# The start of a two-block transformer: another order of turning, splitting and squaring x

## The edit

ScalarE makes h_hi straight from the PSUM banks. VectorE copies a pair in halves: the odd chunk, then h_lo of the pair, then the even chunk (`taken` now counts chunks). Both squares and their sums stand behind the splits of both pairs of a half. In group 0 the first tile's matmuls go in two sweeps, all with h_hi, then all with h_lo. The vectors' rows are turned ahead of the fourth tile instead of the third. The split of weight tile 1 comes before the squares, and that of tile 2 behind them; tile 3's stands ahead of the squares of pairs 2 and 3.

```diff
@@ -91,7 +91,8 @@
 COLUMNS = dict(pe_side=1, step=1)
 TWO_NORMS = dict(pe_side=2, act_side=2, rstd_ready=5)
 PROLOGUE = dict(pe_side=1, step=1)
-TAKE_X = dict(pe_side=1, taken=1)
+TURN_X = dict(pe_side=1)
+FIRST_LO = dict(taken=2, part_lo=1)
 ROWS = dict(pe_side=2, step=3)
 WARM, WARM_BETWEEN = 6, 2
@@ -319,10 +320,14 @@
     for half in range(2):
         pairs = (2 * half, 2 * half + 1)
         for p in pairs:
-            do("take_x", TAKE_X, p)
+            do("turn_x", TURN_X, p)
+            do("first_hi", dict(part_hi=1), gain("norm_mix_g"), p)
+            do("first_lo", FIRST_LO, gain("norm_mix_g"), p)
+        do("first_tiles", {}, 2 * half + 1, 1)
         for p in pairs:
-            do("prep", prep_counts(p, 1), gain("norm_mix_g"), p, 1, True, in_banks=True, reuse=half == 1)
-            do("first_tiles", {}, p + 1, 1 if p < 3 else 0)
+            do("first_squares", dict(squared=1), p)
+            do("first_sum", dict(step=2 if p else 1), p)
+        do("first_tiles", {}, 2, 1 - half)
     summed = b.count["step"]
     do("rows", ROWS)
@@ -815,7 +820,7 @@
                 if first_group and j == 1:
                     turn_pair(2)
                     turn_pair(3)
-                if first_group and j == 2:
+                if first_group and j == 3:
                     turn_rows()
                 if early and j == 2:
@@ -875,18 +880,20 @@
                     for i in range(TB):
                         last = pe.transpose(ps[:, 4 - base, i * P:(i + 1) * P], rstd[:, i * P:(i + 1) * P], ident[:, :])
                     last.then_inc(pe_side, 1)
-                if fresh:
+                if fresh and not (first_group and j == 0):
 
                     pe.wait_ge(part_lo, b.at("part_lo", j + 1 - tiles - since))
                 slot, _v = loaded_at(b, j)
                 if first_group and j == 0:
 
                     pe.wait_ge(tile_hi, 1)
-                    for a in range(2):
-                        for n in range(4):
-                            for m, mov in enumerate((r_hi, r_lo)):
+                    for ready, mov in ((part_hi, r_hi), (part_lo, r_lo)):
+
+                        pe.wait_ge(ready, 1)
+                        for a in range(2):
+                            for n in range(4):
                                 pe.matmul(ps[:, banks[n], :], w_hi[:, slot, a, n * P:(n + 1) * P], mov[:, a, :],
-                                          start=a == 0 and m == 0, stop=False)
+                                          start=a == 0 and mov is r_hi, stop=False)
 
                     pe.wait_ge(tile_lo, 1)
@@ -932,6 +939,7 @@
             if p >= 2:
 
                 pe.wait_ge(part_lo, p - 1)
+                pe.wait_ge(taken, 2 * (p - 1))
             for c in (2 * p, 2 * p + 1):
                 for i in range(TB):
@@ -943,7 +951,7 @@
             pe.wait_ge(gain_in, 16)
             pe.transpose(ps[:, 2, 0:FIRST_ROWS], vrow[0:FIRST_ROWS, 0, :], ident[0:FIRST_ROWS, 0:FIRST_ROWS]).then_inc(pe_side, 1)
 
-        def take_x(p):
+        def turn_x(p):
             if p < 2:
                 turn_pair(p)
@@ -951,6 +959,7 @@
         def turn_rows():
 
             pe.wait_ge(part_lo, 4)
+            pe.wait_ge(taken, 8)
             pe.wait_ge(rows_in, ROWS_IN)
             for r in range(4):
@@ -1405,7 +1414,27 @@
                                           scale=column(w + DC * (k + m) + c))
                 last.then_inc(diag_hi, 1)
 
-        def prep(gain, first, n, split, squares=True, whole=False, last=False, twice=None, in_banks=False, reuse=False):
+        def first_hi(gain, p):
+
+            act.wait_ge(pe_side, p + 2)
+            for a in range(2):
+                c = 2 * p + a
+                if a:
+
+                    act.wait_ge(taken, c)
+                last = act.activation(h_hi[:, c, :], ps[:, 4 + c % 4, :], ACT.Copy, scale=column(gain + c))
+            last.then_inc(part_hi, 1)
+
+        def first_squares(p):
+
+            act.wait_ge(taken, 2 * p + 2)
+            if p >= 2:
+
+                act.wait_ge(step, 2 * p - 2)
+            a = 2 * (p % 2)
+            act.activation(t[:, a:a + 2, :], x[:, 2 * p:2 * p + 2, :], ACT.Square).then_inc(squared, 1)
+
+        def prep(gain, first, n, split, squares=True, whole=False, last=False, twice=None):
@@ -1419,16 +1448,11 @@
                 if not whole:
 
                     act.wait_ge(psum_read, b.at("psum_read", m + 1 - n))
-                if in_banks:
-                    act.wait_ge(taken, p + 1)
                 if split:
                     for c in (2 * p, 2 * p + 1):
                         last = act.activation(h_hi[:, c, :], x[:, c, :], ACT.Copy, scale=column(gain + c))
                     last.then_inc(part_hi, 1)
                 if squares:
-                    if reuse:
-
-                        act.wait_ge(step, b.at("step", -2))
                     if m >= 2:
@@ -1823,9 +1847,16 @@
             dve.wait_ge(pe_side, 1)
             dve.tensor_copy(vec[:, 0:FIRST_ROWS], ps[:, 2, 0:FIRST_ROWS]).then_inc(step, 1)
 
-        def take_x(p):
-            dve.wait_ge(pe_side, b.at("pe_side", 1))
-            dve.tensor_copy(x[:, 2 * p:2 * p + 2, :], ps[:, 4 + 2 * (p % 2):6 + 2 * (p % 2), :]).then_inc(taken, 1)
+        def first_lo(gain, p):
+            dve.wait_ge(pe_side, p + 2)
+            dve.tensor_copy(x[:, 2 * p + 1, :], ps[:, 5 + 2 * (p % 2), :]).then_inc(taken, 1)
+            dve.wait_ge(part_hi, p + 1)
+            lo_of_h(gain, p, True).then_inc(part_lo, 1)
+            dve.tensor_copy(x[:, 2 * p, :], ps[:, 4 + 2 * (p % 2), :]).then_inc(taken, 1)
+
+        def first_sum(p):
+            dve.wait_ge(squared, p + 1)
+            take(p, 2 * (p % 2), 0)
 
         def rows_out():
@@ -1889,7 +1920,7 @@
                     dve.wait_ge(psum_read, b.at("psum_read", m + 1 - n))
                 if split:
                     dve.wait_ge(part_hi, b.at("part_hi", m + 1))
-                    lo_of_h(gain, p, in_banks).then_inc(part_lo, 1)
+                    lo_of_h(gain, p).then_inc(part_lo, 1)
                 if squares:
                     dve.wait_ge(squared, b.at("squared", m + 1))
```

More of the change, by code:

```diff
@@ L1214, in output @@
             turn(TB - 1, 1)
-        schedule(b, dict(prologue=prologue, take_x=take_x, group=group, kv=kv, conv_pe=conv_pe,
+        schedule(b, dict(prologue=prologue, turn_x=turn_x, group=group, kv=kv, conv_pe=conv_pe,
                          ln_centred=ln_centred, ln_sum=ln_sum, gates=gates, attend=attend, output=output))
@@ L1660, in output @@
                 act.activation(xnat[:, i, S:2 * S], ps[:, 2 * i + 1, :], ACT.Copy, scale=small[:, 4 + i:5 + i]).then_inc(gated, 1)
-        schedule(b, dict(prologue=prologue, rows=rows, group=group, kv=kv, split_next=split_next, mem_rows=mem_rows, mem_turn=mem_turn, prep=prep,
+        schedule(b, dict(prologue=prologue, first_hi=first_hi, first_squares=first_squares, rows=rows, group=group, kv=kv, split_next=split_next, mem_rows=mem_rows, mem_turn=mem_turn, prep=prep,
                          first_tiles=split_tiles, prep_all=prep_all, tables_out=tables_out, skew=skew, diag_hi_first=diag_hi_first, ln_sum=ln_sum, keys_out=keys_out_dma, keys_back=keys_back_dma, conv_pe=conv_pe,
@@ L2140, in output @@
                 dve.tensor_scalar(xnat[:, i, 0:S], ps[:, 2 * i, :], small[:, 4 + i:5 + i], None, ALU.mult).then_inc(t_ready, 1)
-        schedule(b, dict(prologue=prologue, take_x=take_x, rows=rows_out, group=group, kv=kv, mem_turn=mem_turn, prep=prep, prep_all=prep_all,
+        schedule(b, dict(prologue=prologue, first_lo=first_lo, first_sum=first_sum, rows=rows_out, group=group, kv=kv, mem_turn=mem_turn, prep=prep, prep_all=prep_all,
                          mem_rows=mem_rows, conv=conv_taps, conv_pe=conv_pe, ln_centred=ln_centred,
```

## The program it belongs to

```python
def rmsnorm(x, g):
    xf = x.astype(jnp.float32)
    y = xf * lax.rsqrt(jnp.mean(xf * xf, axis=-1, keepdims=True) + RMS_EPS)
    return (y * g.astype(jnp.float32)).astype(x.dtype)

def conformer_conv(h, w_pw1, b_pw1, w_dw, b_dw, ln_g, ln_b, w_pw2, b_pw2):
    u = h @ w_pw1 + b_pw1                      # 1024 -> 2048
    a, gate = jnp.split(u, 2, axis=-1)
    u = a * jax.nn.sigmoid(gate)
    u = lax.conv_general_dilated(u, w_dw, ...) + b_dw     # 31 taps, each channel alone
    u = jax.nn.silu(layernorm(u, ln_g, ln_b))
    return u @ w_pw2 + b_pw2

def first_block(x, mem, ...):
    for l in range(2):
        ...
        h = rmsnorm(x, norm_mix_g[l])
        x = x + conformer_conv(h, ...)         # layer 0; forgetting attention in layer 1
        h = rmsnorm(x, norm_mem_g[l])
        mem_n = rmsnorm(mem, norm_memsrc_g[l])
        x = x + memory_cross_attention(h, mem_n, ...)
        x = x + sqrelu_mlp(rmsnorm(x, norm_ff_g[l]), ...)
    return rmsnorm(x, final_norm_g)
# second_block: short convolution, gated MLP, dilated attention, gated MLP
```

## The kernel as it stood

| what | before |
|---|---|
| median of 3 runs | 2670.77 us (2669.98 to 2671.12) |
| the profiled execution, its time | 2670.74 us |
| its span in the trace | 2668.9 us |
| mean granted clock of TensorE | 0.993 |
| PE busy | 2634.1 us (99%) |
| PEld busy | 2183.5 us (82%) |
| POOL busy | 1256.8 us (47%) |
| DVE busy | 1020.6 us (38%) |
| ACT busy | 939.0 us (35%) |
| chain that ended last | PE 96%, DVE 1%, ACT 1% |

### One profiled run, no edit

How to read it: one execution, slowest core, us unless ns; L and a number is a source line. 1 busy time by engine, 2 the same in 40 slices (tenths; PEclk the granted TensorE clock), 3 DMA queues, 4 the chain that set the end, 5 groups by cost and what they waited for, 6 DMA issues and landing times.

```text
span 2668.9 us, 31663 instructions
## 1 busy us (share of the span) xinstructions
PE 2634.1 (99%) x12431; PEld 2183.5 (82%) x12431; DVE 1020.6 (38%) x1350; ACT 939.0 (35%) x1301; POOL 1256.8 (47%) x620
## 2 busy tenths in 40 slices
PE   8999999999999999999999999999999999999998
PEld 6887888888888788888888888888888878888887
DVE  6985434122144464341222563311114245421212
ACT  4444443222233473432222413322224246322223
POOL 3654534444444584444443444444444468444442
PEclk9999999999999999999999999999999999999999
DMA  5452513322332214132222332233333322333331
GB/s 164 127 174 64 187 50 108 98 95 95 101 97 87 80 49 166 59 99 96 95 96 93 99 99 95 87 107 95 98 95 94 95 80 69 98 97 101 95 95 56
DMA packets 171439, 262.44 MB, mean 98 GB/s; under 512 B 16418, under 2 KB 80346, under 8 KB 170282
## 3 DMA queue, kind: packets, MB, share of 16 engines
q1 hardware_dynamic: 161018, 236.34, 27.9%
q10 hardware_dynamic: 10288, 24.26, 2.6%
HBM read 254.17 MB, written 11.61 MB: 100 GB/s over the span
## 4 chain that ended last, share of the span: by engine, by line
PE 96%; DVE 1%; ACT 1%; POOL 0%; issue 0%; DMA 0%; ACTq 0%; SPq 0%; DVEq 0%
PE ps L911 84%; PE ps L1152 2%; PE ps L994 2%; PE ps L1009 2%; PE ps L1110 1%; PE ps L1135 1%; PE ps L1085 1%; PE ps L1056 1%; POOL w_lo L725 0%; PE ps L796 0%; PE ps L1072 0%; PE ps L1028 0%; DVE q_lo L1676 0%; PE ps L888 0%; PE ps L1039 0%
## 5 line engine op out<-in xcount | busy, mean ns | idle before, releaser
L725 POOL TENSOR_TENSOR w_lo<-stage,w_hi 128x1024 fp32r<-128x1024 f32 x444 | 1079.2, 2439 | 1275.8 <-ACT w_hi L1233 1275.6
L1233 ACT ACTIVATE w_hi<-stage 128x1024 fp32r<-128x1024 f32 x444 | 463.0, 1055 | 1119.9 <-PE ps L911 1088.9
L911 PE MATMUL ps<-h_hi,w_hi 128*128 128x512 f32 x1912 | 749.9, 392 | 0.0
L911 PE MATMUL ps<-h_lo,w_hi 128*128 128x512 f32 x1912 | 744.7, 390 | 0.0
L911 PE MATMUL ps<-h_hi,w_lo 128*128 128x512 f32 x1912 | 744.6, 389 | 0.0
L911 PEld LDWEIGHTS ps<-h_hi,w_hi 128*128 128x128 f32 x1912 | 359.4, 188 | 77.8 <-issue 3.6
L911 PEld LDWEIGHTS ps<-h_lo,w_hi 128*128 128x128 f32 x1912 | 359.4, 188 | 76.3 <-issue 2.4
L911 PEld LDWEIGHTS ps<-h_hi,w_lo 128*128 128x128 f32 x1912 | 359.4, 188 | 74.9
L911 PE MATMUL ps<-mid_hi,w_hi 128*128 128x512 f32 x992 | 386.0, 389 | 1.4 <-POOL w_lo L725 1.4
L911 PE MATMUL ps<-mid_hi,w_lo 128*128 128x512 f32 x992 | 385.9, 389 | 0.0
L911 PE MATMUL ps<-mid_lo,w_hi 128*128 128x512 f32 x992 | 385.9, 389 | 0.0
(11 more groups left out here) (239 smaller groups left out, 2685.4 us busy)
## 6 DMA issues: line engine op xcount, KB each, us to landing
stage<-in_ff_w SPq DMA_DIRECT2D x256, 256.0 KB, 2.9
stage<-in_ffn_w_gate SPq DMA_DIRECT2D x88, 256.0 KB, 2.8
stage<-in_ffn_w_up SPq DMA_DIRECT2D x88, 256.0 KB, 3.0
stage<-in_ffn_w_down SPq DMA_DIRECT2D x88, 256.0 KB, 2.9
stage<-in_conv_pw_w SPq DMA_DIRECT2D x48, 256.0 KB, 3.2
stage<-in_conv_w_in SPq DMA_DIRECT2D x48, 256.0 KB, 3.0
stage<-in_attn_w_qkv SPq DMA_DIRECT2D x48, 256.0 KB, 3.0
stage<-in_mem_wk SPq DMA_DIRECT2D x32, 256.0 KB, 3.0
```

The costliest lines, as they stand in the source:

```text
L725: pool.tensor_tensor(w_lo[:, slot], stage[:, wo_stage(b, j, after)], w_hi[:, slot].bitcast(F32), ALU.subtract).then_inc(tile_lo, 1)
L911: last = pe.matmul(ps[:, banks[n], 0:width], lhs, mov, start=k == 0 and m == 0, stop=k == 2 * tiles - 1 and m == 2)
L1233: act.activation(w_hi[:, slot], stage[:, wo_stage(b, m, after)], ACT.Copy).then_inc(tile_hi, 1)
```

## A guess before measuring

TensorE was taken to bound the kernel, 2634.1 of 2668.9 us busy. Group 0's end moves from 48.3 to 41.5, 6.8 us, less about 0.4 for the clock: 6.4 us gained, 2664.3 us, range 2661.4 to 2667.6.

## Timing with the edit

New time over old: 0.998, so close to no change.

| | before | after |
|---|---|---|
| median of 14 runs each, same chip | 2669.3 us (2667.3 to 2671.12) | 2663.98 us (2662.33 to 2664.96) |
| ratio, 95% interval | | 0.998 (0.9972 to 0.9987) |
| the profiled execution, its time | 2670.74 us | 2664.3 us |
| its span in the trace | 2668.9 us | 2662.5 us |
| mean granted clock | 0.993 | 0.995 |

The changed kernel is 5.3 us faster; the interval of the ratio makes that 3.5 to 7.5 us.

What follows compares the result with a forecast made beforehand.

Steps and rivals of the forecast that it cites:

- The first gap: TensorE idle 2.23 us from 11.75 for pair 0's low parts; goes, as the first pass needs only high parts, at 10.6.
- The gap of 2.63 us ahead of the vectors' rows: TensorE idle for pair 3's low parts; goes, as the turning moves behind tile 2 and the parts come near 28 us.
- group 0 ends early: TensorE alone would end group 0 near 39.5 us instead of 48.3.
- The add held up beside GpSimd: VectorE add of two SBUF operands beside the GpSimd subtraction: 2.77 us instead of 0.69, two such delays.
- a second full delay: Second of two VectorE adds held up beside GpSimd, each 2.77 us instead of 0.69, ahead of x's last copy.
- The last copy of x: Put near 28.9 us by two add delays; ScalarE issues the load of mem at 29.0.
- ScalarE's chain ends behind TensorE: From mem's load at 29.0: 4.7 to land, 2.4 squares, 1.6 table and root, 3.1 weight tiles, 0.7 rstd; ends 41.5.
- The wait of some 2 us at the end of group 0: TensorE waits some 2 us at the end of group 0 for ScalarE's chain, which ends at 41.5.
- The low clock behind the new wait: TensorE's clock falls again behind the wait at group 0's end, 1.8 us, most of it absorbed in the convolution.
- a wait of 1.6 us in the convolution: TensorE's wait for VectorE's taps, whose start is early by the full amount; absorbs most of the low clock's loss.
- The prediction's way to the other side: ScalarE chain 1.5 us later, low clock not absorbed: 3.4 us gain, 2667.4 us; within 0.2% 0.30, slower 0.02.
- its late chain: In the way to the other side: the ScalarE chain with mem comes 1.5 us later than put.

## Afterwards

### Why the prediction was right, and where a step of it was not

**The main cause.** The gain of 5.3 us (2669.3 to 2663.98, ratio 0.998) comes from turning the vectors' rows one tile later. With that one line changed in the kernel before, it took 2663.99 us (ratio 0.9977); with that line alone taken out of the changed kernel, it took 2666.87 us (0.999). So the line alone is enough for the whole gain, and without it about half is left. The rows' turn needs the bank that holds pair 3, and TensorE, in order, stood 2.63 us for it and then ran the third tile at a mean granted clock of 0.55 over its first 4 us, 7.36 us where 5.47 is usual. One tile later the pair is out of its banks: the last copy ended at 28.2 us, and the rows were turned at 30.75. The Trainium skill, "TensorE: Matmul & The Clock Gate", section "What's actually happening", says the same of the two levels: the gate passes half of the pulses, 1.2 GHz, until activity releases it. The rows agree: 0.55 right behind the idle time, 1.00 from 38.5 us on.

**What the other parts of the change gave.** Taken without the later turn they gave 2.8 us (2669.65 to 2666.87 us on one chip); on top of it nothing that the times show. With the later turn they bring TensorE to group 0's end at 39.2 us, 9.1 us ahead of before. But they put the squares and the copies of x later, with them ScalarE's load of mem (28.20 instead of 24.74 us), and ScalarE, once mem is in, still has two squares of mem, the root of their sums, three weight tiles and the root for group 0 to do. In the changed kernel that chain, not TensorE, then sets when group 1 proceeds. The table shows it, each row from one profile:

| kernel | ScalarE splits the fifth tile from | the convolution's 120 matmuls begin | between |
|---|---|---|---|
| before | 36.22 | 171.79 | 135.6 |
| changed, rows ahead of tile three | 36.69 | 168.70 | 132.0 |
| changed | 36.93 | 166.35 | 129.4 |
| changed, first tile in one sweep | 36.77 | 166.24 | 129.5 |
| changed, mem loaded at 16.3 us | 34.53 | 164.02 | 129.5 |
| before with the later turn alone | 35.19 | 164.69 | 129.5 |
| the same, mem loaded at 30.1 us | 38.60 | 168.19 | 129.6 |
| changed, root ahead of the splits | 37.27 | 166.38 | 129.1 |

In the first two TensorE was late itself, with group 0 ending at 48.2 and 45.1 us. In the last the root stands ahead of the split. In the five others the distance is 129.4 to 129.6 us, though the start of the chain moved by 4.1 us (34.53 to 38.60); an edit of the load of mem alone moved it by 2.4 us in the changed kernel and by 3.4 us in the one with the later turn alone. What ScalarE waits for ahead of that start is not the same in all: it is the load of mem in the changed kernel, but with the later turn alone (2.92 us of waiting) and with mem loaded early (1.42 us) it is the table of rel_bias, which VectorE makes behind TensorE's turn of the rows. Loading mem earlier gave 1.8 us more by the medians (2662.18 us, the intervals overlap) and 2.3 us in the trace; holding it back took the gain of the later turn away (2668.82 us).

**The first gap goes, as forecast; the reason given for it was the smaller part.** TensorE had stood 2.23 us ahead of the first tile. The prediction said that the first pass, all with high parts, would not need the low ones, and the high parts came at 10.7 us (forecast 10.6). But the low parts came at 12.15 as well, and the first tile began behind the warming matmuls at 12.32. With the changed kernel's first tile in one sweep, low and high parts by turns, the first tile waited 0.78 us, began at 12.20 and the kernel took 2664.39 us, as long as with two (2663.98) within the noise. By the timelines the rest of the gap of 2.2 us closes because ScalarE reads PSUM itself and VectorE does the low parts of pair 0 ahead of the copies of pair 1; that was read from the traces and not tried alone.

**The gap of 2.63 us ahead of the vectors' rows goes and group 0 ends early: right.** Forecast 39.5 us, measured 39.16, with the clock at 1.00 all the way from 12.4.

**The add held up beside GpSimd: right.** One add of two SBUF operands took 2.76 us again, from 18.68, beside a GpSimd subtraction from 18.23 to 20.89, against 0.69 alone; another ahead of it took 2.02 where the prediction put a second full delay. The last copy of x ended at 28.2 us, forecast 28.9. The Trainium skill, "SBUF — State Buffer", section "Who interferes with whom", states that a VectorE instruction with two SBUF inputs contends with a GpSimd instruction that reads SBUF. The trace agrees, and the copies and subtractions from PSUM beside the same GpSimd instructions kept their lengths (0.68 and 1.41 us for two).

**ScalarE's chain ends behind TensorE: right, its root at 40.5 us for a forecast of 41.5. The wait of some 2 us at the end of group 0: right in size, wrong in what it is for.** The prediction had TensorE wait for the root. In the profile it waited 1.88 us, to 41.04, for GpSimd's low part of the fifth weight tile, which follows the first of ScalarE's three tile splits. With the root moved ahead of these splits, 3.1 us earlier, the wait was still there, 2.13 us. That the sum by way of the root gave nearly the same moment is luck.

**What the prediction left out** is the piece behind the root: VectorE's reciprocal of rstd, 3.35 us, and the evictions and the sigmoid behind it, which end at 48.0. TensorE waited 1.27 us for them ahead of the turn of mem. Before, the reciprocal ended at 47.0, inside group 0, and the evictions and the sigmoid ran beside the next tile, to 52.5, so that TensorE did not wait for them at 53.70. That wait is most of what makes 7.2 us of lead into 5.7.

**The low clock behind the new wait.** The prediction charged 1.8 us for a low clock behind the wait at the end of group 0 and took back all but 0.4, because a wait of 1.6 us in the convolution would absorb it. In the changed kernel's profile the clock stayed at 1.00 behind the 1.88 us. With the first tile in one sweep it fell behind 2.05 us of waiting (7.28 us for the tile), and the convolution's 120 matmuls began no later (166.24 against 166.35 us): TensorE reached the turn of mem at 48.15, where VectorE's data were ready at 47.8 anyway. So nearly all of the loss is absorbed there, by the wait for VectorE's eviction, and not in the convolution: the wait of 1.6 us that was to absorb it is 1.6 before and after.

**The sum.** Forecast 6.4 us of gain, from 2670.77 to 2664.3 us (the difference is 2664.4); measured 5.3 by the medians, and 5.4 where the convolution's 120 matmuls begin. The forecast was 6.8 us of lead when TensorE goes on behind group 0, less 0.4 for the clock. In the profile the lead there was 7.2 us and the clock cost nothing, 0.4 us better in each of the two terms; the piece left out behind the root then took 1.5 us of it by the turn of mem, and 0.2 more went up to the 120 matmuls. (The prediction's way to the other side, 6.8 less 1.5 and 1.8, is 3.5 us of gain and not 3.4; its late chain did not come, as the root was 1.0 us early.) That the absolute time fits within 0.3 us is partly luck, as the median of before was itself 1.5 us lower over 14 runs. The two profiled executions are 6.4 us apart; the 1.0 us that arises behind the start of the 120 matmuls was not traced to a cause.

### What to carry to other kernels

When one engine is freed of two waits, follow the engines behind it up to the next point where it must meet them: here a chain over a load, seven ScalarE instructions and the two ways behind them, GpSimd's part of a weight tile and VectorE's reciprocal of 3.4 us, ended behind TensorE and took 3.4 of the 9.1 us back. Try each part of a change alone: one moved line alone gave all of the gain, and a reordered sweep none. A forecast wait that comes out in its size can still be a wait for something else; look at what released it. A load that depends on nothing should not be issued behind a wait that it does not need (here 2.3 us in the trace).

### What the runs showed of the hardware that was not expected

Idle stretches at the same place and of nearly the same length did not always cost the clock. Behind 2.23 us of idle time, in the kernel before, 16 matmuls took 5.50 us (granted clock 0.53 from 14.0 to 17.3 us); behind 1.83 us, with the later turn alone, the same 16 took 3.88 (1.00). Behind the wait at the end of group 0 the clock stayed high once (1.88 us of waiting) and fell three times (2.05, 2.13 and 2.88 us; 7.28 to 7.34 us for 24 matmuls instead of 5.47). What decides between the two the runs do not show.

VectorE's reciprocal of 128x512 took 3.35 us, where an add of the same size took 0.69: a reciprocal of a full tile is a term of its own in such a sum.
